# Expert products on 96 stationary columns instead of 128, in a two-layer decoder trunk

## What was changed

All products of the experts take columns 0 to 95 of the stationary tiles and write 96 partitions of their banks. The next expert's rows are gathered for 96 places (`row_from[0:PLACES]`), turned by a 96x96 identity, and rounded for 96 columns of each k. The zeros of `hT` and the wait for them go. The first expert's rows are still turned and rounded at 128, in `first_pe` and beside it; its products read 96 of them.

```diff
-        xe_rows = place("xe_rows", [P, D], at=XT_AT + 12288)
+        xe_rows = place("xe_rows", [PLACES, D], at=XT_AT + 12288)
...
+        def gathered_bank(r):
+            return pb[2 + r].rearrange("p (k t) -> p k t", k=4)[:, :, 0:PLACES]
...
-            nc.scalar.activation(xe_hi[:, 4 * r:4 * r + 4, :].rearrange("p k t -> p (k t)"), pb[2 + r],
-                                 ACT.Copy).then_inc(gather_hi, 1)
+            nc.scalar.activation(xe_hi[:, 4 * r:4 * r + 4, 0:PLACES], gathered_bank(r), ACT.Copy).then_inc(gather_hi, 1)
...
-            nc.vector.tensor_tensor(xe_lo[:, 4 * r:4 * r + 4, :].rearrange("p k t -> p (k t)"), pb[2 + r],
-                                    f32(xe_hi[:, 4 * r:4 * r + 4, :].rearrange("p k t -> p (k t)")),
-                                    ALU.subtract).then_inc(gathered, 1)
+            nc.vector.tensor_tensor(xe_lo[:, 4 * r:4 * r + 4, 0:PLACES], gathered_bank(r),
+                                    f32(xe_hi[:, 4 * r:4 * r + 4, 0:PLACES]), ALU.subtract).then_inc(gathered, 1)
...
-                ins = nc.tensor.transpose(pb[2 + r][:, kk * P:kk * P + P], xe_rows[:, k * P:k * P + P],
-                                          const("ident"))
+                ins = nc.tensor.transpose(pb[2 + r][:, kk * P:kk * P + PLACES], xe_rows[:, k * P:k * P + P],
+                                          const("ident")[0:PLACES, 0:PLACES])
...
-                gp.wait_ge(unit_used, U_MOE + 4 + NBUF)
-                for t in hT_hi + hT_lo:
-                    nc.gpsimd.memset(f32(t[:, :, PLACES:P]), 0.0).then_inc(zero_set, 1)
...
-                                      in_offset=bass.IndirectOffsetOnAxis(ap=row_from, axis=0)).then_inc(rows_in, 16)
+                                      in_offset=bass.IndirectOffsetOnAxis(ap=row_from[0:PLACES], axis=0)).then_inc(rows_in, 16)
...
-                        ins = mm3(bank, xe_hi[:, k, :], xe_lo[:, k, :], w_hi[:, buf, w], w_lo[:, buf, w],
-                                  k == 0, k == KD - 1)
+                        ins = mm3(bank[0:PLACES], xe_hi[:, k, 0:PLACES], xe_lo[:, k, 0:PLACES], w_hi[:, buf, w],
+                                  w_lo[:, buf, w], k == 0, k == KD - 1)
...
-                    pe.wait_ge(zero_set, 4)
...
-                        ins = mm3(pb[4 + nn], hT_hi[c % 2][:, t, :], hT_lo[c % 2][:, t, :], w_hi[:, buf, w],
-                                  w_lo[:, buf, w], c == 0 and t == 0, c == LAST and t == 3)
+                        ins = mm3(pb[4 + nn][0:PLACES], hT_hi[c % 2][:, t, 0:PLACES], hT_lo[c % 2][:, t, 0:PLACES],
+                                  w_hi[:, buf, w], w_lo[:, buf, w], c == 0 and t == 0, c == LAST and t == 3)
```

More of the change, by code:

```diff
@@ L235, in trunk @@
                              "out_done"))
-        y_left, zero_set = sem("y_left"), sem("zero_set")
+        y_left = sem("y_left")
         left_sq, left_mean, gained, act_scaled = (sem(n) for n in ("left_sq", "left_mean", "gained", "act_scaled"))
@@ L2107, in down_last @@
                         pe.wait_ge(split_ready, UPE * q + (U_MOE + n + 1))
-                    ins = mm3(pb[4 + nn], hT_hi[LAST % 2][:, t, :], hT_lo[LAST % 2][:, t, :], w_hi[:, buf, w],
-                              w_lo[:, buf, w], False, t == 3)
+                    ins = mm3(pb[4 + nn][0:PLACES], hT_hi[LAST % 2][:, t, 0:PLACES], hT_lo[LAST % 2][:, t, 0:PLACES],
+                              w_hi[:, buf, w], w_lo[:, buf, w], False, t == 3)
                     if (t, nn) == (3, 0):
@@ L2266, in first_pe @@
                     k, w = 2 * n + kk, slice(kk * 512, kk * 512 + 512)
-                    ins = mm3(pb[0], xe_hi[:, k, :], xe_lo[:, k, :], pre_hi[n][:, w], pre_lo[n][:, w], k == 0,
-                              k == KD - 1)
+                    ins = mm3(pb[0][0:PLACES], xe_hi[:, k, 0:PLACES], xe_lo[:, k, 0:PLACES], pre_hi[n][:, w],
+                              pre_lo[n][:, w], k == 0, k == KD - 1)
                 ins.then_inc(unit_used, 1)
```

## What the kernel has to compute

```python
logits = (xf @ router).astype(jnp.float32)
top_logits, top_idx = lax.top_k(logits, TOP_K)          # TOP_K = 2 of N_EXPERTS = 8
gates = jax.nn.softmax(top_logits, axis=-1)
...
def expert_block(args):
    xb, e = args
    return (jax.nn.silu(xb @ w_gate[e]) * (xb @ w_up[e])) @ w_down[e]   # 1024 -> 3584 -> 1024
...
out = jnp.zeros((T, D), h.dtype).at[buf_tok].add((yg * buf_gate[:, None]).astype(h.dtype))
```

## Baseline

| what | value |
|---|---|
| time, median of 3 | 1515.23 us (1513.42 to 1515.32) |
| span of the profiled execution | 1511.8 us |
| TensorE (PE) busy | 1497.7 us, 99% |
| weight loads (PEld) busy | 1234.1 us, 82% |
| VectorE (DVE) busy | 1264.4 us, 84% |
| ScalarE (ACT) busy | 1100.5 us, 73% |
| HBM | 454.00 MB, mean 300 GB/s |
| lines 320 to 322 (`mm3`) in the chain that ended last | 26%, 25%, 25% |

### One profiled run, no edit

One profiled execution on the slowest core, in us unless ns is written; L12 is line 12 of the kernel. 1 busy time (PEld: TensorE's weight loads), 2 busy tenths in 40 slices (PEclk: granted clock), 3 DMA queues, 4 the chain that ended last, 5 costly groups with the idle time before them and its releaser, 6 DMA issues.

```text
span 1511.8 us, 22222 instructions
## 1 busy us (share of the span) xinstructions
PE 1497.7 (99%) x7288; PEld 1234.1 (82%) x7288; DVE 1264.4 (84%) x1562; ACT 1100.5 (73%) x1397; POOL 25.8 (2%) x25
## 2 busy tenths in 40 slices
PE   9999999999999999999999999999999999999997
PEld 7778888888877778888888888888888888888886
DVE  5578676766677689999999999999999999999997
ACT  6565555555567767887888888888788888788886
POOL 0000000000000000000000000000000000000000
PEclk9999999999999999999999999999999999999999
DMA  9533364555555369999999999999999999999970
GB/s 343 190 114 133 143 251 169 212 203 196 189 172 181 140 223 401 413 393 398 389 368 391 381 377 378 379 376 375 380 395 366 382 392 361 388 390 360 411 278 30
DMA packets 193512, 454.00 MB, mean 300 GB/s; under 512 B 8208, under 2 KB 12176, under 8 KB 193200
## 3 DMA queue, kind: packets, MB, share of 16 engines
q1 hardware_dynamic: 190848, 443.72, 78.7%
q0 software_dynamic: 2608, 9.57, 2.3%
HBM read 447.37 MB, written 5.90 MB: 300 GB/s over the span
## 4 chain that ended last, share of the span: by engine, by line
PE 93%; DVE 0%; ACT 0%; issue 0%; ACTq 0%
PE bank L320 26%; PE bank L322 25%; PE bank L321 25%; PE bank L1551 6%; PE bank L1554 3%; PE bank L2082 1%; PE bank L392 1%; PE bank L1526 0%; PE bank L1374 0%; PE bank L1365 0%; PE bank L1847 0%; PE bank L378 0%; PE bank L1404 0%; PE bank L1355 0%; PE bank L1528 0%; PE bank L2198 0%
## 5 line engine op out<-in xcount | busy, mean ns | idle before, releaser
L333 DVE TENSOR_TENSOR w_lo<-ring_low,w_hi 128x1024 fp32r<-128x1024 f32 (+2 forms) x442 | 532.1, 1216 | 85.8 <-ACT w_hi L329 58.1
L329 ACT ACTIVATE w_hi<-ring_low 128x1024 fp32r<-128x1024 f32 (+2 forms) x442 | 465.5, 1055 | 131.9 <-PE bank L322 124.7
L333 DVE TENSOR_TENSOR w_lo<-ring,w_hi 128x1024 fp32r<-128x1024 f32 x330 | 397.2, 1222 | 35.2 <-ACT w_hi L329 12.4
L329 ACT ACTIVATE w_hi<-ring 128x1024 fp32r<-128x1024 f32 x328 | 346.5, 1061 | 81.3 <-PE bank L322 81.3
L320 PE MATMUL bank<-w_hi,xe_hi 128*128 128x512 f32 x888 | 350.4, 395 | 0.0
L322 PE MATMUL bank<-w_hi,xe_lo 128*128 128x512 f32 x888 | 346.1, 390 | 0.0
L321 PE MATMUL bank<-w_lo,xe_hi 128*128 128x512 f32 x888 | 345.5, 389 | 0.0
L322 PEld LDWEIGHTS bank<-w_hi,xe_lo 128*128 128x128 f32 x888 | 166.7, 188 | 35.4
L320 PEld LDWEIGHTS bank<-w_hi,xe_hi 128*128 128x128 f32 x888 | 166.8, 188 | 33.4 <-DVE w_lo L333 0.5
L321 PEld LDWEIGHTS bank<-w_lo,xe_hi 128*128 128x128 f32 x888 | 166.9, 188 | 33.0
L320 PE MATMUL bank<-w_hi,hT_hi 128*128 128x512 f32 x448 | 175.8, 392 | 0.0
(11 more groups left out here) (348 smaller groups left out, 1669.7 us busy)
## 6 DMA issues: line engine op xcount, KB each, us to landing
ring<-m_gate_dram SPq DMA_DIRECT2D x72, 1024.0 KB, 6.8
ring_low<-m_down_dram SPq DMA_DIRECT2D x72, 1024.0 KB, 6.6
ring<-m_up_dram SPq DMA_DIRECT2D x56, 1024.0 KB, 7.0
ring_low<-m_up_dram SPq DMA_DIRECT2D x56, 1024.0 KB, 6.7
ring_low<-m_gate_dram SPq DMA_DIRECT2D x40, 1024.0 KB, 6.3
ring<-m_down_dram SPq DMA_DIRECT2D x40, 1024.0 KB, 6.6
ring_low<-f_gate_dram SPq DMA_DIRECT2D x14, 1024.0 KB, 5.5
ring_low<-f_up_dram SPq DMA_DIRECT2D x14, 1024.0 KB, 6.6
```

What stands on the lines that cost most here:

```text
L329: nc.scalar.activation(w_hi[:, buf, 0:width], src, ACT.Copy).then_inc(hi_ready, 1)
L333: nc.vector.tensor_tensor(w_lo[:, buf, 0:width], src, f32(w_hi[:, buf, 0:width]), ALU.subtract).then_inc(split_ready, 1)
```

## Measured

Change in run time: +0.50%.

| | before | after |
|---|---|---|
| time, median | 1515.28 us (1513.42 to 1515.89) | 1521.97 us (1521.80 to 1522.29) |
| span of the profiled execution | 1511.8 us | 1520.0 us |
| PE busy, share | 1497.7 us, 99% | 1505.6 us, 99% |
| weight loads busy, share | 1234.1 us, 82% | 1126.8 us, 74% |
| DVE busy | 1264.4 us | 1263.7 us |

The change makes the kernel slower: the ratio after to before is 1.0050, with a 95% interval of 1.0036 to 1.0065, or 6.7 us.

The account below looks back on a forecast made before the run. The prediction took TensorE, never idle over 897.5 us, as the bound, with the spacing of its products unchanged. Two small gains, 1.5 us from transposes and 1.7 us from bare loads, sum to 3.2 us: 1512 us, range 1496 to 1516 us.

Parts of the forecast that it names:

- TensorE bounds the stretch, with no wait in it: Where the change acts, TensorE sets the time: never idle over 897.5 us, at full granted clock; VectorE has 7% slack.
- The spacing of a steady run follows the 512 moving columns and stays: Products start every 0.23 us in a run; the 188 ns stationary load fits under it, so narrowing gains nothing there.
- The rival on the fast side: About 15 ns of each 0.23 us go with stationary width; a quarter saved on 4,032 products: about 1497 us; three in ten.
- The rival on the slow side: Narrower operands hide loads less well; 26 ns paid on each of 4,032 products: about 1617 us; slower by over 0.2%: 0.12.
- Shorter transposes of the gathered rows: The 56 transposes of gathered rows move 96 columns instead of 128: 27 ns each, 1.5 us in all.
- shorter loads where no product hides them: Bare stationary loads, about 8 per expert, 64 in all, each about 26 ns shorter with 32 columns fewer: 1.7 us.

## Looking back

### Why the prediction was wrong

The kernel became 0.50% slower (interval 0.36 to 0.65%), where the forecast was 1512 us, 3 us faster, and a range up to 1516 us. The main cause is the spacing of the experts' 4,032 products: with 96 instead of 128 stationary columns a product of 512 columns starts every 230.0 ns instead of 227.1, which over 3,900 gaps is 11.4 us. That it is the products and nothing else of the change was shown by two kernels that each did one half: with the products alone at 96 columns the kernel took 1523.36 us against 1513.56, and with the rows alone gathered, turned and rounded for 96 places 1512.64 us.

- **TensorE bounds the stretch, with no wait in it: right.** It was busy for all of 897.5 us before and after, at a granted clock of 1.00, the level of 2.4 GHz. With the gather, the transposes and the rounding on ScalarE and VectorE shortened and the products left at 128 columns, no change of the time was resolved (ratio 0.9996, interval 0.9986 to 1.0005).
- **The spacing of a steady run follows the 512 moving columns and stays: wrong, and this is the step that failed.** Early in the kernel before, products of 384 moving and 128 stationary columns start every 173.3 ns, so 512 columns take an estimated 213 ns, and about 13 ns of the settled spacing of 226.7 ns do not go with the moving columns. The prediction took a load of 188 ns under a spacing of 227 as hidden, and so its width as free. The load is hidden, as it ends 36 ns ahead of its product at 128 columns and 66 ns at 96. But the width is not free: the load became shorter (162 ns) and the spacing 2.9 ns longer, a term that the sum had at nothing.
- **The rival on the fast side, that this remainder shrinks with the width: wrong in sign.** It grew, from 13.3 ns to 16.7 in settled runs (226.7 and 230.0 ns).
- **The rival on the slow side, that a stationary operand below full width hides its load less well: right in the direction of the time alone.** Slower had a chance of 12%. The price was the 26 ns of 32 columns on each product, 1617 us; measured are 2.9 ns, 1522 us. And its mechanism is not what the trace shows, since a narrower load ends further ahead of its product: 36, 52, 66 and 93 ns in the mean at 128, 112, 96 and 64 columns.
- **Shorter transposes of the gathered rows, 1.5 us, and shorter loads where no product hides them, at the start of a run, 1.7 us: right.** They measure 1.3 us (eight transposes in 0.60 instead of 0.79 us, seven times) and 1.8 us (first gaps of 288 instead of 316 ns, 66 times). They give back 3.1 of the 11.4 us.

What the width does is known in part. With products of 112 columns the kernel took 1523.2 us and with 64 columns 1522.93 us, each in one run and against 1513.56, so the price does not grow in proportion to the missing columns. With the down products alone at 96 columns the kernel took 1518.47 us against 1513.65; their stretches stood at 230.0 ns and those of gate and up at 227.4, so the price is local to the stretch. With one narrow product between two wide ones all three gaps were long (mean 231.1 ns, 1528.97 us against 1513.82), so it is not a toll of each narrow operand either. What the runs show is that of these widths only a stretch of products that are all 128 columns wide settles to the shortest spacing, 226.7 ns. Why is open. Some rhythm between loads and products would fit, but was not shown, and no kernel separated the width of the load from that of the output, which are one number in a matmul.

The load records run on one line, from 134 ns at 64 columns through 162 at 96 and 174 at 112 to 188 ns at 128, and only the spacing sets 128 apart. The Trainium skill, "TensorE: Matmul & The Clock Gate", section "Weight-path perf modes", says that a fast weight load is on when the number of weights is 128 and the type is not FP32. If the rounded float32 of these products does not count as FP32, 128 would by that rule be set apart as the spacings here have it; but the load records show no faster load at 128, so whether it is at work here was not shown.

### What to carry to other kernels

A stationary operand filled up to 128 columns can be cheaper than its useful part: with 512 moving columns of rounded float32, products with the 32 unused columns started 3 ns closer together. In such a stream keep the width of the load, and judge a cut by the spacing of starts over some thirty products, since TensorE's busy share was 99% both times and its load times looked better after the change. The transposes can still be cut to the useful rows, which gave back 1.3 us in the trace. And do not mix widths from one product to the next: one narrow product in three cost more than three (1528.97 against 1523.36 us).

### What was not expected of the hardware

- The spacing of a run depends on its past. Before the change the second to seventh gap of a run had a mean of 230.6 ns, no better than with 96 columns, and from the eighth gap on the mean was 226.8 or less. With 96 columns the spacing stood at 230.0 from the second gap on and did not settle lower. With 112 columns the runs after the row lookup stayed at 233.4 ns while the others settled at 228.8 to 229.0.
- A narrow operand makes its wide neighbours slower: 232.7 ns between two products of 128 columns, when every third product had 96.
- Where no product hides a load, at the start of a run, its width counts, but not in proportion: first gaps of 316, 305, 288 and 285 ns at 128, 112, 96 and 64 columns. From 96 to 64 the load record falls by 28 ns and the first gap by 4.
